# Order of splits, scalings and norms at the layer edges of a two-model transformer kernel

### What does this kernel compute?

```python
def second_block(x, norm_gains, ...):
    h = x
    for i in range(4):
        kind, j = i % 3, i // 3
        xn = rms_norm_2(h, norm_gains[i, 0])
        if kind == 0:   m = stick_breaking_mixer(xn, sb_w_qkv[j], sb_w_o[j])
        elif kind == 1: m = short_conv_mixer(xn, conv_w_in[j], conv_w[j], conv_w_out[j])
        else:           m = gla_mixer(xn, gla_w_in[j], gla_w_gate_up[j], ...)
        h = h + rms_norm_2(m, norm_gains[i, 1])
        f = squared_relu_mlp(rms_norm_2(h, norm_gains[i, 2]), ffn_w_up[i], ffn_w_down[i])
        h = h + rms_norm_2(f, norm_gains[i, 3])
    return h

def squared_relu_mlp(xn, w_up, w_down):
    return jnp.square(jax.nn.relu(xn @ w_up)) @ w_down
```

### Which lines change?

The arithmetic stays the same; instructions move within their engines' programs, and a few are cut into one per token tile.

1. Feed-forward: the splits of the second block's first two weight tiles stand between tile 0 and tile 1 of ReLU (ScalarE) and square (VectorE), where all four stood behind both.
2. `post`: VectorE makes the low part of quad 1 and the variance before it multiplies the first half of tile 1. ScalarE takes the mean square of tile 0 of `H` before the quads of tile 1.
3. Mixers with a skewed block: roots and scales are asked for per token tile (two roots of one column on GpSimd for one of two), ScalarE evicts tile 0 as soon as its scale is there and splits weights behind each eviction, and the first scaled block comes before the step `scales`. In the gated layer `gk` 0 also comes before `gates`.
4. Scaled blocks: VectorE evicts before it makes the weight tile that the same block released, not after.
5. Output projection of the attention layers: one wait per head pair (`heads`) instead of a wait for all at its start.
6. Behind the experts (`res2`): the first variance is asked for before the update of tile 1, and ScalarE no longer waits for both tiles of `H`.
7. The selectors of the second gather are written behind expert 15's gating.

```diff
@@ -208,8 +208,8 @@
             add("nblk", ("sv", 0), 4, 4, which)
+            add("tblk", ("sq", 0), 1, 2, which)
             add("scales", layer, 1)
-            add("tblk", ("sq", 0), 1, 2, which)
             add("tblk", ("sk", 0), 1, 2, which)
...
@@ -233,12 +233,12 @@
             add("nblk", ("gv", 0), 4, 4)
+            add("tblk", ("gq", 0), 1, 2)
             add("scales", layer, 1)
             add("galow", None, 1)
-            add("tblk", ("gq", 0), 1, 2)
+            add("tblk", ("gk", 0), 1, 2)
             add("gates", None, 2)
-            for c in range(2):
-                add("tblk", ("gk", c), 1, 2)
+            add("tblk", ("gk", 1), 1, 2)
             add("gcum", None, 3)
...
@@ -972,6 +972,8 @@
                     split.upto(s.k + s.nk + 1)
+                elif skewed(s):
+                    pass
                 elif s.name in ("tblk", "nblk", "up", "nhalf"):
...
@@ -1029,11 +1031,13 @@
                     if j == 2:
-                        for q in range(4):
-                            x_hi_quad(j, q)
-                    if j >= 2:
                         for t in range(NT):
+                            for q in (2 * t, 2 * t + 1):
+                                x_hi_quad(j, q)
+                            act.wait_ge(h_ready, nh - 2 * (NT - 1 - t))
                             mean_sq_h(t, 0)
+                    if j > 2:
+                        mean_sq_h(1, 0)
                 elif s.name == "bias":
...
@@ -1054,13 +1058,15 @@
                     kind, c = a
-                    if skewed(s):
-                        hear_dve()
                     for t in range(NT if a != ("gg", 1) else 0):
+                        if skewed(s):
+                            hear_dve()
                         dst = {"z": ZS, "va": VA}[kind][:, t, :] if kind in ("z", "va") else \
...
                            scale=HS[:, 0, t:t + 1] if kind in ("sv", "gv", "gg") else 1.0)
+                        if skewed(s):
+                            split.upto(s.k + s.nk + 2 + 2 * t)
                 elif s.name == "scales":
...
@@ -1167,9 +1173,10 @@
                         split.upto(s.k + 4)
+                        h_wait()
+                        mean_sq_h(0, 0)
                         for q in (2, 3):
                             x_hi_quad(n, q)
-                    for t in range(NT):
                         h_wait()
...
@@ -1186,8 +1193,7 @@
                     split.upto(s.k + 4)
-                    for t in range(NT):
-                        h_wait()
+                    nh += 2 * NT
                 elif s.name == "logits":
...
@@ -1322,7 +1326,9 @@
                     split.upto(s.k + 4)
-                    relu(units_of(s))
+                    relu(units_of(s), 0)
+                    split.upto(s.k + 6)
+                    relu(units_of(s), 1)
                     split.upto(s.k + 8)
...
@@ -1501,6 +1507,8 @@
                         x_wait(j // 2)
+                    if heads:
+                        done_wait(pe, heads[j])
                     if mixed and j == n - tail - 1:
...
@@ -1798,9 +1808,9 @@
                         pe.wait_ge(logits_free, SBH * (1 + a // 4))
-                        wait_units(mixed)
                     rows_acc(XT if a == 0 else OT, range(KC), s.k, True, True, x_waits=a in (0, 2),
-                             norm=1 + 2 * a if a else None, mixed=(u - 4, u - 2) if a == 3 else None)
+                             norm=1 + 2 * a if a else None, mixed=(u - 4, u - 2) if a == 3 else None,
+                             heads=mixed if a in (1, 4) else None)
                 elif s.name == "router":
...
@@ -2314,16 +2326,26 @@
                 if skewed(s):
+                    tell_act(dve.tensor_copy(HS[:, 0, 0:1], roots(scale_req)[:, 0:1]))
+                    scale_req = ask(1, 0)
                     split.upto(s.k + s.nk + 1)
-                    tell_act(dve.tensor_copy(HS[:, 0, :], roots(scale_req)[:, 0:NT]))
+                    tell_act(dve.tensor_copy(HS[:, 0, 1:2], roots(scale_req)[:, 0:1]))
                     dve.wait_ge(d2a, n_d2a)
...
                     if a[0] == "gv":
+                        split.upto(s.k + s.nk + 2)
                         tell_pe(dve.tensor_tensor(XF[:], XTh[:].bitcast(F32), XTl[:].bitcast(F32), ALU.add))
...
                     split.upto(s.k + s.nk + 1)
+                elif s.name == "tblk" and a[0] in SCALED:
+                    split.upto(s.k + s.nk + SPL - 1)
+                    if a in FIRST:
+                        first_block = (*a, u)
+                    else:
+                        by_scales(*a, u)
+                    split.upto(s.k + s.nk + SPL)
                 elif s.name in ("tblk", "nblk", "up", "nhalf"):
...
@@ -2415,12 +2438,11 @@
                         else:
-                            scale_req = inv_rms(0, NT)
+                            scale_req = inv_rms(0, 1)
                             link(dve.memset(HS[:, 2, :], EPS))
...
                     done_wait(dve, u)
-                    if a == 1:
-                        by_scales(*first_block)
+                    by_scales(*first_block)
                 elif s.name == "ba":
...
@@ -2632,12 +2654,14 @@
                     row = gb_row()
-                    for t in range(NT):
-                        by_row(t, row)
-                        update(t)
+                    by_row(0, row)
+                    update(0)
+                    by_row(1, row)
                     frow = gb_row()
-                    for t in range(NT):
-                        final(t, ask(t, 4))
+                    first = ask(0, 4)
+                    update(1)
+                    final(0, first)
+                    final(1, ask(1, 4))
                     split.upto(s.k + 4)
...
@@ -2740,6 +2759,11 @@
                         gate_up(a, u)
+                    if a == EXPERTS // 2 - 1:
+                        for t in range(NT):
+                            for g in range(2):
+                                ins = select(t, 2 + g, SELR[:, t, g * P:g * P + P])
+                        ins.then_inc(selr_ready, 1)
                 elif s.name == "edown":
...
@@ -2771,59 +2795,57 @@
 
-                    def rows_of(t):
+                    def second_half(t):
+                        dve.wait_ge(acc_full, 2 * nacc + 1 + t)
+                        dve.tensor_tensor(XS[:, t, 512:1024], ACC[:, 2 * t + 1, :], row[:, 512:1024], ALU.mult)\
+                            .then_inc(half_scaled, 1)
+
+                    def first_half(t):
                         nonlocal nsq
-                        dve.wait_ge(acc_full, 2 * nacc + 1 + t)
-                        for c in (1, 0):
-                            cc = slice(512 * c, 512 * c + 512)
-                            if c == 0:
-                                nsq += 1
-                                dve.wait_ge(half_squared, nsq)
-                            ins = dve.tensor_tensor(XS[:, t, cc], ACC[:, 2 * t + c, :], row[:, cc], ALU.mult)
-                            if c == 0:
-                                link(ins)
-                            else:
-                                ins.then_inc(half_scaled, 1)
-
-                    def rescaled(t, between=None):
+                        nsq += 1
+                        dve.wait_ge(half_squared, nsq)
+                        link(dve.tensor_tensor(XS[:, t, 0:512], ACC[:, 2 * t, :], row[:, 0:512], ALU.mult))
+
+                    def variance(t):
                         nonlocal nvar
...
                                                  ALU.add, ALU.add).then_inc(var_ready, 1)
-                        if between:
-                            between()
+
+                    def rescaled(t):
                         dve.wait_ge(half_scaled, nsq)
...
 
-                    rows_of(0)
+                    second_half(0)
+                    first_half(0)
+                    variance(0)
                     rescaled(0)
                     if a == ("ffn", 3):
-                        rows_of(1)
+                        second_half(1)
+                        first_half(1)
+                        variance(1)
                         rescaled(1)
...
                         split.next += 2
-                        rows_of(1)
+                        second_half(1)
                         x_lo_quad(n, 1)
-
-                        def last_tile():
-                            lo_wait(dve, s.k + 2)
-                            split.upto(s.k + 4)
-
-                        rescaled(1, last_tile)
+                        variance(1)
+                        first_half(1)
+                        lo_wait(dve, s.k + 2)
+                        split.upto(s.k + 4)
+                        rescaled(1)
                         for q in (2, 3):
...
                 elif s.name == "ffn":
-                    def square(us):
-                        for t in range(NT):
-                            done_wait(dve, us[t])
```

(9 more changed lines are left out.)

37 lines of the change are left out of this document (15 added, 22 removed).

### What does the profiler show before the change?

The page is one execution under the profiler, slowest core; times in us unless marked ns, Lnnn a source line. Parts: engine busy times, 40 slices in busy tenths (PEclk is TensorE's granted clock), DMA queues, the critical chain, the costliest instruction groups (busy, mean ns, idle before and its releaser), DMA issues. The chain is left out here.

```text
span 1961.3 us, 30256 instructions
## 1 busy us (share of the span) xinstructions
PE 1835.7 (94%) x11062; PEld 1592.5 (81%) x11062; DVE 1216.8 (62%) x1618; ACT 1081.0 (55%) x1546; POOL 92.8 (5%) x78
## 2 busy tenths in 40 slices
PE   6999989799999979999989999999999998999998
PEld 3987678688778769789979889987779997977997
DVE  5668565789889844455556655556465555446555
ACT  6556554477778646554443454455554445655443
POOL 2000000100000000000010100010110001001000
PEclk8999999899999989999999999999999999999999
DMA  8646643389899933355554555544345554335552
GB/s 330 141 163 222 225 155 108 108 321 371 317 344 370 335 108 108 119 180 184 192 178 155 172 183 188 189 159 140 129 157 187 186 190 171 106 110 171 183 183 85
DMA packets 104328, 373.67 MB, mean 191 GB/s; under 512 B 12968, under 2 KB 13552, under 8 KB 104226
## 3 DMA queue, kind: packets, MB, share of 16 engines
q1 hardware_dynamic: 101010, 362.29, 53.8%
q0 software_dynamic: 3216, 9.97, 2.2%
HBM read 369.06 MB, written 3.15 MB: 190 GB/s over the span
## 5 line engine op out<-in xcount | busy, mean ns | idle before, releaser
L756 DVE TENSOR_TENSOR s_wlo<-s_raw,s_whi 128x1024 fp32r<-128x1024 f32 x666 | 802.3, 1228 | 462.9 <-ACT s_whi L749 462.0
L749 ACT CAST s_whi<-s_raw 128x1024 fp32r<-128x1024 f32 x684 | 701.9, 1050 | 499.3 <-PE work L1380 326.8
L1380 PE MATMUL work<-s_xth,s_whi 128*128 128x256 f32 x1696 | 489.6, 289 | 19.4 <-DVE s_wlo L756 16.0
L1380 PE MATMUL work<-s_xtl,s_whi 128*128 128x256 f32 x1696 | 485.3, 286 | 0.0
L1380 PE MATMUL work<-s_xth,s_wlo 128*128 128x256 f32 x1696 | 485.0, 286 | 0.0
L1380 PEld LDWEIGHTS work<-s_xth,s_whi 128*128 128x128 f32 x1696 | 330.9, 195 | 27.3 <-issue 22.3
L1380 PEld LDWEIGHTS work<-s_xtl,s_whi 128*128 128x128 f32 x1696 | 331.2, 195 | 1.0
L1380 PEld LDWEIGHTS work<-s_xth,s_wlo 128*128 128x128 f32 x1696 | 330.9, 195 | 0.0
L1380 PE MATMUL acc<-s_whi,s_oth 128*128 128x512 f32 x768 | 301.1, 392 | 5.6 <-DVE s_otl L2171 5.6
L1380 PE MATMUL acc<-s_wlo,s_oth 128*128 128x512 f32 x768 | 299.8, 390 | 0.0
L1380 PE MATMUL acc<-s_whi,s_otl 128*128 128x512 f32 x768 | 299.5, 390 | 0.0
(11 more groups left out here) (312 smaller groups left out, 1654.0 us busy)
## 6 DMA issues: line engine op xcount, KB each, us to landing
s_raw<-in_weights SPq DMA_DIRECT2D x684, 512.0 KB, 4.2
s_gb<-in_brow POOLq DMA_DIRECT2D x12, 512.0 KB, 5.3
bias_rows<-s_arena POOLq DMA_DIRECT2D x1, 2048.0 KB, 47.2
s_h<-in_x SPq DMA_DIRECT2D x1, 1024.0 KB, 11.7
s_arena<-bias_rows POOLq DMA_DIRECT2D x2, 512.0 KB, 6.8
out<-s_h SPq DMA_DIRECT2D x2, 512.0 KB, 2.8
s_cst<-in_cst SPq DMA_DIRECT2D x1, 900.0 KB
s_arena<-bias_rows POOLq DMA_DIRECT2D x2, 256.0 KB, 5.6
```

What stands on the lines that cost most here:

```text
L749: act.copy(whi[:, k % SPL, :], raw[:, k % RAW, :]).then_inc(hi_made, 1)
L756: eng.tensor_tensor(wlo[:, k % SPL, :], raw[:, k % RAW, :], whi[:, k % SPL, :].bitcast(F32), ALU.subtract)\
L1380: return pe.matmul(o, lhs, rhs, start=start, stop=stop, **kw)
```

### How fast was the old version?

| what | value |
|---|---|
| median of 3 runs | 1962.43 us |
| the profiled execution's own time | 1962.97 us |
| its span, first to last instruction | 1961.3 us |
| TensorE busy | 1835.7 us, 94% |
| VectorE busy | 1216.8 us, 62% |
| ScalarE busy | 1081.0 us, 55% |
| GpSimd busy | 92.8 us, 5% |
| mean granted clock of TensorE | 0.973 of full |
| traffic | 373.67 MB, mean 191 GB/s |

### What was predicted before the run?

TensorE, 94% busy, paces the kernel, so time lost at layer edges counts. Terms 12.5 + 6.6 + 0.4 + 2.2 + 5.7 + 2.5 + 3.5 + 1.8 + 5.0 = 40.2 us, from 1962.97 to 1923 us; range 1910 to 1940.

### What happened to the run time?

New time over old: 0.9756, so faster.

The changed kernel takes 1916.24 us (median of 4 runs, 1913.65 to 1919.86) against 1962.06 us for the kernel before beside it: a ratio of 0.9756, with a 95% interval of 0.974 to 0.9772. That is 45.8 us less, where 39.4 (1962.43 less 1923) were forecast from the median shown. In a second series the same kernel took 1920.21 us and the ratio was 0.977 (0.9755 to 0.9785); by the two ratios the gain is 45 to 48 us.

What follows compares the result with a forecast made beforehand.

Steps and rivals of the forecast that it cites:

- Feed-forward: Second block's first matmuls, four places: the wait for weight copies and low parts goes, 3.1 us each, 12.5 us.
- margins of 0.4 and 0.7 us: Feed-forward second block: first low part ready 0.4 us before the first block ends, second tile 0.7 us before it is wanted.
- Residual of tile 1: Six places before a skewed block: second quad's low part comes earlier, then TensorE waits for H; 1.1 us each, 6.6 us.
- First scaled block: Three places: scaled block's matmuls come before the scales matmul, idle 2.2 us becomes 1.45; 0.75 us each, 2.2 us.
- Scaled evictions: Evicting before the weight tile: first logits 2.6 us, four holes in the loop 2.3, behind the cumulative sum 0.8; sum 5.7.
- Output projection, gather, behind the experts: Attention projections no longer wait for the last head, selectors written earlier, ScalarE not held for both H tiles: 2.5, 3.5, 1.8 us.
- The clock: Five half-clock stretches of TensorE behind shrinking holes (726, 849, 1327, 1460, 1665), 1.35 us each: 5.0 us taken (0 to 8).
- The clock gives nothing back: Rival, chance 0.15: remaining holes still bring half-rate stretches and three holes without one get one; 1932 us.
- the splits stay late: Rival, chance 0.12: feed-forward buffers or ScalarE come too late, the hole keeps copy and difference; 4 x 2.2 back, 1934.5 us.
- the split pipeline is the true bound: Rival, chance 0.02: work put ahead of a low part delays TensorE by its own length, 14.5 us, nothing gained; 1977 us.
- The root wins the shared ports: Rival, chance 0.13: GpSimd's root takes 0.57 us, VectorE's low part starts behind it, H 0.3 us later seven times; 1925 us.
- The signs named: Expected: 0.23 us spacing, quad wait under 0.3, H wait up to 0.7, L756 under 5, gather within 0.5, no feed-forward half clock.

Runs made afterwards that it cites:

- ffn_alone: Kernel before with only the feed-forward order changed (two weight copies between the ReLUs, two low parts between the squares): 1948.46 us, ratio 0.9936.
- post_undone: Changed kernel with the residual order undone (first half of tile 1 ahead of the quad's low part, both mean squares behind the transposed inputs): 1923.21 us, ratio 0.981.
- evict_first: Changed kernel with the scaled eviction put ahead of both low parts of weights instead of between them: 1914.68 us, ratio 0.9739 to the kernel before.

### Why was the prediction right and where it missed?

It was right in direction and within its range, and the likeliest case came true; 1916.2 lies at the lower edge of its own range (1916 to 1930). In the trace the edited part gained 46.6 us where the sum had 40.2. Four steps make 6.7 of that difference of 6.4: the clock (+3.9), the logits that the sum passed over (+2.8), the first scaled block (+1.6) and the residual (-1.6). The rest nearly cancels, which is luck: 0.9 more from other terms, 0.8 for a hole in the gated layer that the sum didn't have, and 1.9 lost in small steps.

- **Feed-forward, 3.1 us each:** 3.13, four times. The margins of 0.4 and 0.7 us held. That the mean square had to move for it was in the working; ffn_alone and post_undone give its price, 0.57 us each.
- **Residual of tile 1, 1.1 us each: mis-sized, 0.83.** The quad gained 1.18. The step that failed is "the new wait is for H". TensorE waits for H at none of the six edges. Late next was ScalarE's copy of a weight tile (1420.24 to 1421.36), which stands behind the mean squares of the accumulator while TensorE came 1.2 us earlier: 0.35 lost. H came about when forecast, its first half some 2.4 us behind GpSimd's second weight tile (forecast 2.3), but TensorE came later than forecast. The short root (0.55 us) gains nothing here: with its old 1.48 us it would have ended at 1423.04, and the update, behind VectorE's own low part, starts at 1423.13. Sum 5.0 for 6.6.

```profile
1420.24 1.12 ACT L749 CAST s_whi<-s_raw 128x1024 fp32r<-128x1024 f32 x1
...
1421.41 0.73 PE L1386 MATMUL work<-s_whi,s_xth 128*128 128x512 f32 x2 [0.19 <-ACT s_whi L749]
```

- **First scaled block, 0.75 us each: mis-sized, 1.25** by the two traces, 1.05 by undoing it. The low part ended 0.6 us behind the block instead of 1.1, and the second tile was 0.2 late instead of 0.35.
- **Scaled evictions, 5.7 us: a place was missed.** The sum had first logits, two places in the loop and the gated block, and these gave 2.9, 2.4 and 1.0. It passed over logits 6: 2.8 us. In the loop two steps of the attention mixer, `suffix` and `mixv`, stand between a key block and the logits that need it; ahead of logits 6 there is only `suffix`, so the eviction has 0.8 us less to cover it and the hole is 1.62 instead of 0.80. The wait stands in the trace of before under "issue", which names no line, and I had looked at waits by line:

```profile
1723.15 0.92 PE L1380 MATMUL acc<-s_arena 64*128 64x256 f32 x8 [1.34 <-issue]
```

- **Output projection, gather, behind the experts:** 2.6, 3.5 and 2.1 for 2.5, 3.5 and 1.8. The 0.9 us longer queue cost 1.0 as said, but at the gather's next products and not at the next expert's third tile.
- **The clock, 5.0 us: mis-sized, 8.9.** Of the five half-rate stretches counted on, four went (849, 1327, 1460, 1665) and the one at 726 stayed. But a sixth, at 528 behind the gather, went with its hole, and one of the three behind the experts. In the gated layer one went (of the two at 1392) and one came (at 1352 in after). That is 20.5 us less at half rate for 8.9 us, 1.5 per stretch of 3.4, where 1.35 was read from the earlier trace rows.
- **The rivals.** "The clock gives nothing back", "the splits stay late" and "the split pipeline is the true bound" fell: evict_first puts even more ahead of the low parts and is no slower. "The root wins the shared ports" had the root's length right (0.55 us) and the rest wrong: VectorE put a PSUM product in front, so neither waits for the other, and H comes behind VectorE's low part as before.
- **The signs named:** spacing of 0.23 behind the block, no wait of the quad, gather 0.14 us behind the transposes and no half clock behind the feed-forward blocks came true. TensorE's wait for L756 is 5.6 us, not under 5, and the wait for H of up to 0.7 us did not appear. No hole came at the gates' sum (1.00 to 0.03 us).
